# Denominators of attention: one row inverted as 128x8 and broadcast through device memory, in place of 64 equal rows

**Profile.** The page is one execution under the profiler, slowest core; times in us unless marked ns, Lnnn a source line. Parts: engine busy times, 40 slices in busy tenths (PEclk is TensorE's granted clock), DMA queues, the critical chain, the costliest instruction groups (busy, mean ns, idle before and its releaser), DMA issues.

```text
span 3204.5 us, 48803 instructions; the slowest of 8 cores (3180.4 to 3204.5 us)
## 1 busy us (share of the span) xinstructions
PE 2962.2 (92%) x15337; PEld 1448.6 (45%) x15616; DVE 1826.6 (57%) x2420; ACT 1580.1 (49%) x2696; POOL 1155.7 (36%) x852
## 2 busy tenths in 40 slices
PE   3988989888899999999999899999998999999999
PEld 2555444444444444444445554444443444444444
DVE  4466567776532358627744666777754325772671
ACT  3454478777633155415415545878882114450560
POOL 3544334443200055434426452444421004453442
PEclk9999999999999999999999999999999999999999
DMA  9644342422447199739565553121204246984542
GB/s 200 109 80 84 39 71 39 62 38 38 60 89 127 39 254 127 106 115 141 97 147 106 105 73 54 25 40 25 40 21 53 27 86 175 159 117 102 85 60 92
DMA packets 369696, 281.03 MB, mean 88 GB/s; under 512 B 155814, under 2 KB 327974, under 8 KB 367286
## 3 DMA queue, kind: packets, MB, share of 16 engines
q0 software_dynamic: 221104, 121.70, 30.2%
q1 hardware_dynamic: 146038, 147.81, 17.5%
q10 hardware_dynamic: 2304, 8.39, 0.8%
HBM read 322.69 MB, written 34.88 MB: 112 GB/s over the span
## 4 chain that ended last, share of the span: by engine, by line
PE 61%; DVE 11%; DMA 8%; issue 7%; ACT 5%; POOL 4%; SPq 3%; DVEq 0%; ACTq 0%; another core or an unknown queue 0%; POOLq 0%
PE bp L304 43%; PE bp L643 9%; PE bp L477 3%; DVE Rd L1182 3%; ACT pT L670 3%; DVE qaug L1164 3%; PE bp L490 3%; PE bp L459 2%; DMA Rd<-TB 2%; DMA wuv<-w_up 2%; DMA wa<-w_ada 2%; POOL VH L1500 1%; SPq L1648 1%; ACT rs L670 1%; DMA Gb<-g_dr 1%
## 5 line engine op out<-in xcount | busy, mean ns | idle before, releaser
L670 ACT ACTIVATE pT<-bp 128x1024 bf16<-128x1024 f32 (+3 forms) x640 | 553.9, 891 | 117.3 <-PE bp L480 55.1
L477 PE MATMUL bp<-qaug,kaug 70*128 70x512 bf16 (+3 forms) x1280 | 361.1, 351 | 45.1 <-ACT pT L670 38.7
L304 PE MATMUL bp<-hT,wug 128*128 128x512 bf16 x1380 | 319.7, 382 | 22.1 <-DMA wuv<-w_up 14.5
L490 PE MATMUL bp<-pT,VH 128*128 128x512 bf16 (+3 forms) x1247 | 335.7, 348 | 3.8 <-DVE TB L1175 1.8
L1580 POOL TENSOR_TENSOR gT<-cg,cv 128x1024 bf16<-128x1024 f32 x88 | 210.1, 2388 | 302.2 <-DVE cv L1294 302.2
L304 PE MATMUL bp<-hT,wuv 128*128 128x512 bf16 x1380 | 316.3, 379 | 1.5
L643 PE MATMUL bp<-wdn,gT 128*128 128x512 bf16 x1380 | 303.1, 379 | 1.5
L1491 POOL TENSOR_TENSOR sq<-raw 128x512 bf16<-128x512 f32 x120 | 140.6, 1172 | 399.0 <-DVE raw L1151 319.3
L1182 DVE RECIPROCAL Rd<-Rd 128x256 f32<-128x256 f32 x128 | 220.8, 1739 | 30.5 <-DMA Rd<-TB 28.6
L304 PEld LDWEIGHTS bp<-hT,wug 128*128 128x128 bf16 x1408 | 138.0, 98 | 191.6 <-issue 30.0
L477 PEld LDWEIGHTS bp<-qaug,kaug 70*128 70x128 bf16 x1280 | 122.0, 98 | 203.7 <-issue 110.2
(11 more groups left out here) (183 smaller groups left out, 5514.8 us busy)
## 6 DMA issues: line engine op xcount, KB each, us to landing
xs<-x SPq DMA_DIRECT2D x48, 512.0 KB, 9.7
wug<-w_up POOLq DMA_DIRECT2D x44, 512.0 KB, 6.4
wuv<-w_up POOLq DMA_DIRECT2D x44, 512.0 KB, 8.4
out<-x SPq DMA_DIRECT2D x32, 512.0 KB, 10.5
xq<-out SPq DMA_DIRECT2D x32, 512.0 KB, 4.5
out<-ot SPq DMA_DIRECT2D x32, 512.0 KB, 3.5
wa<-w_ada POOLq DMA_DIRECT2D x12, 1024.0 KB, 16.3
wdn<-w_down POOLq DMA_DIRECT2D x10, 1024.0 KB, 11.7
```

The lines of the kernel that those rows point to most:

```text
L304: ins = e.matmul(o, lhsT=l, rhs=r, start=(i == 0), stop=(i == n - 1))
L477: ins = e.matmul(o[:, qo:512], lhsT=kaug[i2][hd][0:70, i * 128:(i + 1) * 128], rhs=qaug[i2][hd][0:70, 512 * g + qo:512 * g + 512], start=T ...
L490: ins = e.matmul(bk(4 + hd)[:, qo:512], lhsT=va[:, i, 64 * hd:64 * hd + 128], rhs=pT[n % 4][:, hd, qo:512], start=(i == 0), stop=(i == 4 * ...
L670: return e.activation(out=o, in_=i, func=func, **kw)
```

**Starting point.**

- time, median of 3: 3206.92 us (3195.45 to 3439.77)
- profiled execution, its own time: 3206.01 us
- its span, slowest core: 3204.5 us (cores 3180.4 to 3204.5)
- mean granted TensorE clock, each core: 0.988 to 0.992
- PE busy: 2962.2 us (92%)
- DVE busy: 1826.6 us (57%)
- ACT busy: 1580.1 us (49%)
- POOL busy: 1155.7 us (36%)
- DMA, mean: 88 GB/s

**Reference program.**

```python
def forgetting_attention(q, k, v, log_f):       # q, k, v: (B, 16, S, 64)
    Fcum = jnp.cumsum(log_f, axis=-1)
    for blk in range(S // Q_BLOCK):
        q0, q1 = blk * Q_BLOCK, (blk + 1) * Q_BLOCK
        logits = jnp.einsum("bhqd,bhkd->bhqk", q[:, :, q0:q1], k[:, :, :q1]) * scale
        logits = logits + Fcum[:, :, q0:q1, None] - Fcum[:, :, None, :q1]
        mask = jnp.arange(q0, q1)[:, None] >= jnp.arange(q1)[None, :]
        p = jax.nn.softmax(jnp.where(mask, logits, -jnp.inf), axis=-1)
        outs.append(jnp.einsum("bhqk,bhkd->bhqd", p.astype(v.dtype), v[:, :, :q1]))
```

**Change tried.** Rd is no longer filled with 64 copies of each denominator ahead of the inversion. SP takes one row of denominators of each head and spreads its 512 elements over 64 partitions, eight in each (rc, 128x8). DVE inverts rc in one instruction. SP writes rc to a buffer in device memory (r_dr), waits for it to land, and reads each head's row back into 64 partitions of Rd. POOL now waits for this last transfer. The step at which DVE inverts is 5, 5, 5, 4 after a group's end (before 10 and 12, 6 and 8, 5 and 7, 4 and 6), and the step at which POOL multiplies is 12, 12, 12, 9 (before 14, 10, 9, 8). SP handles the groups one after the other, waiting inside each.

```diff
-INVERT = (10, 6, 5, 4)
+INVERT = (5, 5, 5, 4)
+DIVIDE = (12, 12, 12, 9)
...
+    r_dr = nc.dram_tensor("r_dr", [2, 2, 512], F32, kind="Internal").ap()
...
+    rc = [const(f"rc{i}", [128, 8], F32) for i in range(2)]
...
-                w.wait_ge(sem(f"f_sw{k}"), 32 * (gi // 2))
                 e.tensor_copy(out=TA[k][:], in_=bk(4))
                 e.tensor_copy(out=TB[k][:], in_=bk(5)).then_inc(sem("f_oc"), 1)
 
-            def recip(pp, g, half):
+            def recip(pp, g):
                 gi = 4 * pp + g
                 k = gi % 2
-                hs = slice(256 * half, 256 * half + 256)
-                w.wait_ge(sem(f"f_sw{k}"), 32 * (gi // 2 + 1))
-                e.reciprocal(out=Rd[k][:, hs], in_=Rd[k][:, hs]).then_inc(sem("f_rd"), 1)
+                w.wait_ge(sem(f"f_sw{k}"), 80 * (gi // 2) + 32)
+                e.reciprocal(out=rc[k][:], in_=rc[k][:]).then_inc(sem("f_rd"), 1)
...
                             if d == INVERT[g]:
-                                recip(q, g, 0)
-                            if d == INVERT[g] + 2:
-                                recip(q, g, 1)
+                                recip(q, g)
...
             o_copy(P0 + 7, 3)
-            recip(P0 + 7, 3, 0)
-            recip(P0 + 7, 3, 1)
+            recip(P0 + 7, 3)
...
-                w.wait_ge(sem("f_rd"), 2 * gi + 2)
+                w.wait_ge(sem(f"f_sw{k}"), 80 * (gi // 2 + 1))
                 w.wait_ge(sem("f_oc"), gi + 1)
...
-                        if q >= 0 and s_ - GRP0[g + 1] % 40 == INVERT[g] + 4:
+                        if q >= 0 and s_ - GRP0[g + 1] % 40 == DIVIDE[g]:
                             attended(P0 + q, g)
...
+            n = 80 * (gi // 2)
             w.wait_ge(sem("f_oc"), gi + 1)
             w.wait_ge(sem("f_hf"), 2 * (gi - 1))
-            e.dma_start(out=Rd[k][0:64, :], in_=TA[k][64:128, :]).then_inc(sem(f"f_sw{k}"), 16)
-            e.dma_start(out=Rd[k][64:128, :], in_=TB[k][0:64, :]).then_inc(sem(f"f_sw{k}"), 16)
+            for hd, T, row in ((0, TA, 64), (1, TB, 0)):
+                e.dma_start(out=rc[k][64 * hd:64 * hd + 64, :],
+                            in_=T[k][row:row + 1, :].rearrange("o (a e) -> o a e", e=8)).then_inc(sem(f"f_sw{k}"), 16)
+            w.wait_ge(sem("f_rd"), gi + 1)
+            e.dma_start(out=r_dr[k].rearrange("h (a e) -> (h a) e", e=8), in_=rc[k][:]).then_inc(sem(f"f_sw{k}"), 16)
+            w.wait_ge(sem(f"f_sw{k}"), n + 48)
+            for hd in range(2):
+                e.dma_start(out=Rd[k][64 * hd:64 * hd + 64, :], in_=r_dr[k, hd].partition_broadcast(64)).then_inc(sem(f"f_sw{k}"), 16)
```

**Outcome.** Change in run time: +0.53%.

The kernel with the change took 3221.61 us (median of 13 runs, lowest 3214.24); the kernel before, beside it, 3202.18 us (13 runs, lowest 3194.74). The ratio of the two is 1.0053, 95% interval 1.0036 to 1.0071: about 17 us slower. The forecast was 3212 us and a range of 3165 to 3262.

What follows compares the result with a forecast made beforehand. PE was taken to set the pace in the two attention stages, with DVE not the limit. 3207 - 30 + 40 = 3217, less a little because ACT catches up while PE stalls, gave 3212 us, range 3165 to 3262.

Steps and rivals of the forecast that it cites:

- DVE stalls 3 to 5 us at group 0's reciprocal, with the next raw copy behind it: Attention stages: group 0's gather waits behind group 3's chain, near 15 us; DVE reaches its reciprocal near 13 us, stalling 3-5 us.
- PE is charged 2.5 us in each of 14 pairs, alike in both stages, and 5 us for the load: PE in attention pairs: 35 us for DVE and POOL stalls, plus 5 us where the 1 MB load meets three transfers.
- -30 us: Attention stages: shorter reciprocals save PE about 25 us of waits for squares and about 3 us at each stage's end.
- +40 us: Attention stages: three serial transfers instead of one cost PE 35 us over 14 pairs, plus 5 us under the ada-weight load.
- SP's chain keeps up, 3165 us: Attention stages: SP keeps up with copies; 25 us, both tails and some ACT waits return, giving 3165 us; no separate chance.

**Why the forecast of slightly slower was right, and where its terms were off.**

**The main cause of the 17 us is the place of one small reciprocal.** DVE inverts group 0's denominators 5 steps after the group's end, ahead of a raw copy. The rows it needs are not there, since SP issues their gather only after group 3's store, wait, broadcast and four loads. In one pair of the first stage (core 0, from 580 us) DVE stood 7.16 us, PE 3.55 and 1.16 us behind it, and the granted clock was 0.67 in the next 10 us. With nothing changed but the gather issued ahead of that store the ratio to the kernel before went from 1.0053 to 1.0003; with SP untouched and the inversion (and POOL's product) three steps later it went to 0.9951.

**The step "DVE stalls 3 to 5 us at group 0's reciprocal, with the next raw copy behind it": right, and too small under a load.** DVE's waits for gathered rows were 64.2 to 69.0 us in the first attention stage and 43.4 to 47.0 us in the second; one was 4.64 us in a pair without a load of ada weights and 7.16 us in one with. In the pair above group 0's gather went out 15.2 us after the start of group 3's copy, as forecast; but DVE was at the reciprocal after 11.1 us, not 13. In a pair of the second stage the two were 12.3 and 10.5 us.

**The step "PE is charged 2.5 us in each of 14 pairs, alike in both stages, and 5 us for the load": wrong in its distribution.** All of the loss is in the first stage (466.7 to 480.7 us); the second stayed at 445.1 and 444.7 us. Reciprocals of 4 columns alone, in the kernel before, shortened the two stages by 15.0 and 10.2 us. By difference (an estimate, which takes gain and cost to add up) the transfers and waits cost about 29 us in the first stage and 10 us in the second, where the forecast had 22.5 and 17.5. The first stage is worse because a 1 MB load of weights meets the chain: group 3's gather took 6.04 us beside it, and about 3 us in a pair of the second stage that has two loads of 256 KB only; the median is 1.8 us. With the load moved away the changed kernel's first stage lost 18.6 us and its ratio was 1.0010, though DVE still waited 56.6 to 61.2 us. But the same move gave the kernel before 13.3 us, so the load is only part of the difference between the two.

**The step that the forecast lacked: the clock.** It counted idle time alone. PE's busy time in the first stage rose from 422 to 431 us and its idle time from 44 to 50 us (means of the cores with complete records, stage length less busy time). So some 9 of the 15 us on these cores are the same matmuls run at a lower granted clock, 0.95 instead of 0.98, and 6 are waiting. In the pair above the clock fell from 1.00 to 0.50 (2.4 to 1.2 GHz) at the end of the wait of 3.55 us, and the matmul of 512 columns that followed took 586 ns instead of 379. In a pair of the second stage, where PE waited 1.37 us, it stayed at 1.00. The first stage of core 0 had eight such falls after the change and two before. The Trainium skill, "TensorE: Matmul & The Clock Gate", section "HAM oscillation — how this bites in real kernels", describes a kernel whose waits for transfers throttle the array again in each tile. The trace agrees in kind: in the first stage the falls come about once a pair.

**The term "-30 us" for 221 us less on DVE: right in kind, somewhat large.** With reciprocals of 4 columns alone in the kernel before it is 22 us (ratio 0.9930). DVE was busy 57% of the time and not the limit; about a tenth of the time taken off it came through.

**The term "+40 us" for the transfers: right in its total.** 17 us of loss and 22 of gain make 39, if the two add up. That the total fits is luck in part, as the forecast held no term for the clock, which is 9 us of it, and took off another 5 us because ACT catches up while PE stands. ACT did: PE's waits for exponentials fell by 5 to 6 us in each stage. Together the terms gave +5 us where +17 was measured; 8 of the 12 us between them are the gain, put too high. The parts differ as well: the store was estimated at 4 us and the broadcast at 3. SP's wait for the store was 4.05 us under the load, but only 1.47 us in a pair of the second batch (issue at 2110.06, next at 2111.53), and the broadcast landed in 2.9 us. The Trainium skill, "DMA: Bandwidth & Descriptors", section "Anatomy of one DMA — SWDGE (gpsimd) path", gives transfers on GpSimd's path a fixed cost of some 2.0 us, puts most of it on the receipt of the write, and says that a wait on a semaphore is done by the issuing sequencer. SP's rows show that wait: SP issued nothing between the store and the broadcast. The store here went out from SP and not from GpSimd, and its 1.47 us, issue included, is below that figure.

**The rival "SP's chain keeps up, 3165 us": did not come about.** With the gather early enough that DVE waits for it little, the kernel was level with the one before, not faster. The reserve lies elsewhere: group 3's product on POOL waits for the broadcast and stands ahead of a square. When it was moved behind the square, PE's waits went over to DVE's copy of group 1 (16.4 us in the second stage) and the ratio became 1.0026. With the inversion of group 0 later, ratio 0.9951, most of the 22 us came back. Why that kernel beats the one with the early gather by about 0.5% shows in the second stage (438.7 against 447.0 us), where PE waited 7.3 to 9.3 us for squares against 13.9 to 15.9. The early gather puts two more issues ahead of group 3's store. In a pair of that stage on core 1 the store went out 2.6 us after the start of group 3's copy instead of 1.6, the product started after 8.2 us instead of 7.0, and the next square after 11.9 instead of 10.3. No run changed this alone.

**What to carry to other kernels.**

A short instruction in an in-order queue costs what it waits for, not what it computes: when 128 long reciprocals become 64 short ones behind three serial transfers, look up when each one's data lands and what stands behind it in the queue. Where one engine issues all transfers and waits between them, the next group's first transfer inherits the last group's whole chain; issue it ahead of the wait, or give its consumer a later place. Where a stall on PE is long enough for the granted clock to fall, as the 3.55 us here and not the 1.37 us, count it twice, once as idle time and once as the matmuls after it at the lower clock. And look at what else is in flight when the chain starts: the same chain cost 29 us in the stage with the 1 MB loads and 10 us in the one without them.

**What the runs showed of the hardware.**

- Towards the end of a wait of PE of 3.55 us the granted clock fell from 1.00 to 0.50 and stayed there from 600 to 606 us, over a wait of 1.16 us; the mean of the 10 us was 0.67. Over a stage the fall of the mean clock from 0.98 to 0.95 cost more (9 us) than the added waits themselves (6 us).
- A reciprocal of 128x8 took 202 ns, of 128x4 177 ns and of 128x256 1752 ns. Four columns more cost 25 ns, so in these small ones most is fixed.
- A gather of 512 numbers from one partition to 64 partitions landed in 1.4 us at the least and 1.8 us in the median, in 2.9 to 3.1 us beside two loads of 256 KB on GpSimd's queue, and in 6.04 us where a load of 1 MB came on top of these.
- POOL's squares became slower with the change (median 1040 to 1348 ns) and its products faster (1482 to 1268 ns). By the rows of the first stage on cores 0 and 1 it goes by what DVE does beside them. A square took 1.03 to 1.04 us while DVE stood or inverted (20 on each core beside a 128x256 reciprocal before), and mostly 1.18 to 1.51 us, in the median 1.35 after the change, beside DVE's product of the raw tile (SCALAR_TENSOR_TENSOR, 64x512). With short reciprocals DVE takes up that product sooner, so the square falls beside it: with reciprocals of 4 columns and no new transfer the median was 1410 ns.
